# Two transformer layers on one core: the second layer's input projection in block products

### Which function is being tuned?

```python
def second_block(x, norm_w, w_in, ...):          # x: (1, 512, 1024), w_in: (1, 1024, 3584), float32
    ...
    xn = _rms(x, norm_w[l])
    h = jnp.einsum('bsd,de->bse', xn, w_in[l])
    qa, ka, va, ga, qr, kr, vr, gr = jnp.split(h, offsets, axis=-1)   # 512 512 512 512 256 256 512 512
    ...
    qa = _rms(qa.reshape(b, s, DA_HEADS, 2, DA_QK_DIM), q_norm_w[l])
    ka = _rms(ka.reshape(b, s, DA_HEADS, 2, DA_QK_DIM), k_norm_w[l])
    oa = _diff_attention(qa, ka, va, lam, slopes)
    oa = (_rms(oa, subln_w[l]) * (1.0 - lambda_init)).reshape(b, s, DA_WIDTH)
    ...
    orr = _bidirectional_retention(qr, kr, vr, ...).reshape(b, s, RET_WIDTH)
    mixed = jnp.concatenate([oa * jax.nn.silu(ga), orr * jax.nn.silu(gr)], axis=-1)
    x = x + jnp.einsum('bse,ed->bsd', mixed, w_out[l])
```

### What does the change do?

Six of the seven groups (all but the attention's values) are made in another way. A group's weights are taken as four blocks of 512x256 and the tokens as four blocks of 512x256; seven block products M1 to M7 (Strassen's, in Winograd's form) are made where eight were, each of 8 matmuls of 128x256. The four sums of weights (S1, S2, one in place, S4), each 128x1024, are made on GpSimd for every group; the four sums of tokens (T1 to T4), each 128x1024, once on VectorE. M1, M6, M7 and M4 accumulate in one bank, M5 and M3 in another and M2 in a third; ScalarE copies the first bank twice and the second once in each group, and VectorE adds those copies to make the four 256x256 pieces of the result. The sums stand in the ring's slots 8 to 11, so that the second layer's weights use slots 0 to 7 alone. The attention's gates are left without their sigmoid until after the attention, where they are turned by four sigmoids and multiplied in by four products; the retention's gates are turned from the summed pieces.

```diff
-        da_jobs = [t_job("w_in_2", t // 2, P * (t % 2), qkT[:, t, :], 4) for t in range(4)]
-        da_jobs += [t_job("w_in_2", 2 + t // 2, P * (t % 2), qkT[:, 4 + t, :], 5) for t in range(4)]
-        da_jobs = da_values + da_jobs
-        da_jobs += [v_job("w_in_2", 6 + c, 0, SW, 2 * i, gtok[:, 2 * i:2 * i + 2, SW * c:SW * c + SW], "silu")
-                    for c in range(2) for i in range(2)]
-        ret_jobs = [t_job("w_in_2", 8, P * t, qkT[:, t, :], scale=HD ** -0.5) for t in range(2)]
-        ret_jobs += [t_job("w_in_2", 9, P * t, qkT[:, 2 + t, :]) for t in range(2)]
-        ret_jobs += [v_job("w_in_2", 10 + c, 0, SW, 2 * i, vtok[:, 2 * i:2 * i + 2, SW * c:SW * c + SW])
-                     for c in range(2) for i in range(2)]
-        ret_jobs += [v_job("w_in_2", 12 + c, 0, SW, 2 * i, gtok[:, 2 * i:2 * i + 2, SW * c:SW * c + SW], "silu")
-                     for c in range(2) for i in range(2)]
+
+        groups = [dict(kind="T", parts=(0, 1), dst=qkT[:, 0:4, :], how="norm", g=4, scale=None),
+                  dict(kind="T", parts=(2, 3), dst=qkT[:, 4:8, :], how="norm", g=5, scale=None),
+                  dict(kind="V", parts=(6, 7), dst=gtok, how="plain", scale=None),
+                  dict(kind="T", parts=(8, 9), dst=qkT[:, 0:4, :], how="plain", scale=HD ** -0.5),
+                  dict(kind="V", parts=(10, 11), dst=vtok, how="plain", scale=None),
+                  dict(kind="V", parts=(12, 13), dst=gtok, how="silu", scale=None)]
+        Q_DA, K_DA, G_DA, QK_RET, V_RET, G_RET = range(6)
...
+        room_8 = ringf[:, 8 * 2048:12 * 2048]
+
+        def spare(at, n):
+            return room_8[:, at:at + n]
+
+        def quarter(at):
+            return spare(at, D).rearrange("p (k c) -> p k c", c=SW)
+        T1, T2, T4, S1, S2, S4 = (quarter(D * n) for n in range(6))
+        kept = [spare(6 * D + 512 * n, 512) for n in range(3)]
+        B11, B12, B21, B22 = (hT[:, 4 * k:4 * k + 4, SW * n:SW * n + SW] for k in range(2) for n in range(2))
+        T3 = B12
...
+        H1, H2 = 1, 2
+
+        def h0_of(G):
+            return bank[7 * (G % 2)]
...
+        def piece(G, name):
+            g = groups[G]
+            rows, cols = (int(c) - 1 for c in name[1:])
+            if g["kind"] == "T":
+                return g["dst"][:, 2 * rows:2 * rows + 2, SW * cols:SW * cols + SW]
+            return g["dst"][:, 2 * cols:2 * cols + 2, SW * rows:SW * rows + SW]
...
+        def pe_mean(pe, G, name):
+            n = norm_at(G, name)
+            pe.wait_ge(z_sq, NORM0 + n + 1)
+            if n >= 2:
+                pe.wait_ge(z_free, FREE0 + n - 1)
+            pe.matmul(bank[3 + n % 2][:, :], head_mean[:, :], sq[n % 2], start=True, stop=True).then_inc(z_mean, 1)
+
+        def pe_group(pe, G, after={}):
+            g = groups[G]
+            w0, w1 = (chunk("w_in_2", part) for part in g["parts"])
+
+            def multiply(name, a, b, to, first):
+                for half in range(2):
+                    own = slice(P * half, P * half + P)
+                    for k in range(4):
+                        left, right = (a[:, k, own], b[:, k, :]) if g["kind"] == "T" else (b[:, k, own], a[:, k, :])
+                        mm = pe.matmul(to[:, SW * half:SW * half + SW], left, right, start=(first and half == 0 and k == 0),
+                                       stop=(half == 1 and k == 3), skip_group_check=True)
+                mm.then_inc(z_done, 1)
+                if name in after:
+                    after[name]()
+            h0, h1, h2 = h0_of(G), bank[H1], bank[H2]
+            arrived(pe, "w_in_2", g["parts"][0])
+            arrived(pe, "w_in_2", g["parts"][1])
+            if G >= 2:
+                pe.wait_ge(g_z, summed(G - 2, "C21"))
+            multiply("M1", w0[:, 0:4, :], B11, h0, True)
+            if G >= 1:
+                pe.wait_ge(g_z, summed(G - 1, "C11"))
+            multiply("M2", w0[:, 4:8, :], B21, h1, True)
+            pe.wait_ge(g_s, 4 * G + 2)
+            pe.wait_ge(h_ok, TOKENS0 + 2)
+            pe.wait_ge(g_c, keeps(G, "M1"))
+            multiply("M6", S2, T2, h0, False)
+            if G >= 1:
+                pe.wait_ge(g_z, summed(G - 1, "C12"))
+            multiply("M5", S1, T1, h2, True)
+            pe.wait_ge(g_s, 4 * G + 3)
+            pe.wait_ge(h_ok, TOKENS0 + 3)
+            pe.wait_ge(g_c, keeps(G, "M1+M6"))
+            multiply("M7", w1[:, 0:4, :], T3, h0, False)
+            pe.wait_ge(g_s, 4 * G + 4)
+            pe.wait_ge(g_c, keeps(G, "M5"))
+            multiply("M3", S4, B22, h2, False)
+            pe.wait_ge(h_ok, TOKENS0 + 4)
+            pe.wait_ge(g_z, summed(G, "C22"))
+            multiply("M4", w1[:, 4:8, :], T4, h0, False)
+
+        def pool_group(pool, G):
+            w0, w1 = (chunk("w_in_2", part) for part in groups[G]["parts"])
+            arrived(pool, "w_in_2", groups[G]["parts"][0])
+            arrived(pool, "w_in_2", groups[G]["parts"][1])
+            if G >= 1:
+                pool.wait_ge(z_done, product(G - 1, "M5"))
+            pool.tensor_tensor(S1, w1[:, 0:4, :], w1[:, 4:8, :], ALU.add).then_inc(g_s, 1)
+            pool.wait_ge(g_s, 4 * G + 1)
+            pool.tensor_tensor(S2, S1, w0[:, 0:4, :], ALU.subtract).then_inc(g_s, 1)
+            pool.wait_ge(g_s, 4 * G + 2)
+            pool.tensor_tensor(w1[:, 0:4, :], w0[:, 0:4, :], w1[:, 0:4, :], ALU.subtract).then_inc(g_s, 1)
+            if G >= 1:
+                pool.wait_ge(z_done, product(G - 1, "M3"))
+            pool.tensor_tensor(S4, w0[:, 4:8, :], S2, ALU.subtract).then_inc(g_s, 1)
+
+        def act_keep(act, G, name):
+            n = K_OF[name] - 1
+            act.wait_ge(z_done, product(G, ("M1", "M6", "M5")[n]))
+            if G >= 1:
+                act.wait_ge(g_z, summed(G - 1, ("C11", "C12", "C22")[n]))
+            scale = groups[G]["scale"] if n < 2 else None
+            act.activation(kept[n], (bank[H2] if n == 2 else h0_of(G))[:, :], ACT.Copy,
+                           scale=1.0 if scale is None else scale).then_inc(g_c, 1)
...
+        def dve_sum(dve, G, name):
+            scale = groups[G]["scale"] if name in ("C11", "C12") else None
+            dve.wait_ge(z_done, product(G, {"C11": "M2", "C22": "M7", "C12": "M3", "C21": "M4"}[name]))
+            z = {"C11": bank[H1], "C22": h0_of(G), "C12": bank[H2], "C21": h0_of(G)}[name]
+            to = piece(G, name)
+            if name == "C21":
+                dve.tensor_copy(to, two(z[:, :])).then_inc(g_z, 1)
+                return
+            n = {"C11": 0, "C12": 1, "C22": 2}[name]
+            dve.wait_ge(g_c, 3 * G + n + 1)
+            if scale is not None:
+                dve.scalar_tensor_tensor(out=to, in0=two(z[:, :]), scalar=scale, in1=two(kept[n]), op0=ALU.mult,
+                                         op1=ALU.add).then_inc(g_z, 1)
+            else:
+                dve.tensor_tensor(to, two(z[:, :]), two(kept[n]), ALU.add).then_inc(g_z, 1)
+
+        def dve_normed(dve, link, G, name):
+            n = norm_at(G, name)
+            r, to = rr[n % 2], piece(G, name)
+            dve.wait_ge(z_r, R0 + n + 1)
+            refine_root_of(dve, link, r, bank[3 + n % 2][:, :], 1.0, sq[n % 2])
+            dve.scalar_tensor_tensor(out=to, in0=to, scalar=gain[:, groups[G]["g"]:groups[G]["g"] + 1], in1=two(r),
+                                     op0=ALU.mult, op1=ALU.mult).then_inc(z_free, 1)
...
                 pe.wait_ge(w_ok, n - O_MOBA + 1)
                 if n >= O_MOBA + 2:
                     pe.wait_ge(t_ok, n - 1)
+                if n == O_MOBA + 1:
+                    pe.wait_ge(g_z, summed(G_DA, "C21"))
...
                     difference(j - 1)
+                if j == 1:
+                    last_gates()
...
+                if n >= AFTER0:
+                    after = n - AFTER0
+                    if after in (2, 3):
+                        sp.wait_ge(main.y, NEXP)
                     elif after < 8:
                         sp.wait_ge(w1_used, 8 * NEXP)
+                    elif after < 10:
+                        sp.wait_ge(z_done, da_values[-1]["at"] + 1)
                     else:
-                        sp.wait_ge(*FREED[n - SLOTS])
+                        sp.wait_ge(z_done, product((after - 10) // 2, "M4"))
...
+            for G in (Q_DA, K_DA, G_DA, QK_RET):
+                pool_group(pool, G)
             pool.wait_ge(o_acc, O_DA)
             pool.wait_ge(s_bias, S_DA)
             pool.iota(ret_dist, pattern=[[448, 2], [1, 448]], base=-384, channel_multiplier=-1,
                       allow_small_or_imprecise_dtypes=True).then_inc(dist_ok, 1)
+            for G in (V_RET, G_RET):
+                pool_group(pool, G)
...
+
+            for G in (Q_DA, K_DA):
+                act_keep(act, G, "M1")
+                if G == K_DA:
+                    act_root(act, link, Q_DA, "C21")
+                act_square(act, G, "C11")
+                act_keep(act, G, "M1+M6")
+                act_root(act, link, G, "C11")
```

(188 more changed lines are left out.)

12 lines of the change are left out of this document (3 added, 9 removed).

### Where does the old version spend its time?

How to read it: one execution, slowest core, us unless ns; L and a number is a source line. 1 busy time by engine, 2 the same in 40 slices (tenths; PEclk the granted TensorE clock), 3 DMA queues, 4 the chain that set the end, 5 groups by cost and what they waited for, 6 DMA issues and landing times.

```text
span 1849.0 us, 31950 instructions
## 1 busy us (share of the span) xinstructions
PE 1750.0 (95%) x13256; PEld 800.8 (43%) x13256; DVE 658.7 (36%) x1615; ACT 385.3 (21%) x936; POOL 139.3 (8%) x209
## 2 busy tenths in 40 slices
PE   5999999999999989999999989999999889999998
PEld 3565546545333333333233323333333255565864
DVE  4468585513322312223223213222222233376130
ACT  2127522502111110111111111011111121262121
POOL 2020000000011010110101101011010000000000
PEclk9999999997999999999999999999999999999999
DMA  9912254125999999999999999999999892100001
GB/s 322 311 48 92 92 143 176 62 75 193 343 396 388 399 409 405 401 396 396 402 400 399 400 398 403 404 398 381 409 399 402 360 302 96 65 1 1 1 1 46
DMA packets 127387, 495.25 MB, mean 268 GB/s; under 512 B 22715, under 2 KB 64613, under 8 KB 78088
## 3 DMA queue, kind: packets, MB, share of 16 engines
q1 hardware_dynamic: 110608, 466.91, 64.9%
q0 software_dynamic: 11264, 19.27, 4.4%
q10 hardware_dynamic: 5368, 7.00, 1.0%
HBM read 481.08 MB, written 17.43 MB: 270 GB/s over the span
## 4 chain that ended last, share of the span: by engine, by line
PE 71%; DMA 21%; DVE 3%; issue 1%; SPq 1%; ACT 1%; POOL 0%; ACTq 0%; POOLq 0%; DVEq 0%
PE bank L1749 22%; DMA ring<-in_exp_w_dram 20%; PE bank L440 10%; PE bank L1772 10%; PE bank L453 8%; PE bank L986 6%; PE bank L642 1%; PE bank L653 1%; PE bank L633 1%; SPq L1125 1%; DMA arena<-in_x_dram 1%; PE bank L415 1%; PE bank L1737 1%; DVE arena L911 1%; PE bank L1946 1%
## 5 line engine op out<-in xcount | busy, mean ns | idle before, releaser
L1749 PE MATMUL bank<-ring,arena 128*32 128x512 f32 x5568 | 638.2, 599 | 27.2 <-DMA ring<-in_exp_w_dram 18.1
L1749 PEld LDWEIGHTS bank<-ring,arena 128*32 128x32 f32 x5568 | 170.8, 110 | 379.0 <-issue 328.9
L1772 PE MATMUL bank<-ring,arena 128*32 128x512 f32 (+1 forms) x3392 | 308.4, 516 | 18.9 <-DMA ring<-in_exp_w_dram 17.7
L1772 PEld LDWEIGHTS bank<-ring,arena 128*32 128x32 f32 x3392 | 109.5, 110 | 221.4 <-issue 174.3
L1437 ACT ACTIVATE arena<-bank,mod,small 128x96 f32<-128x96 f32 (+2 forms) x256 | 87.6, 424 | 545.1 <-PE bank L1737 545.1
L440 PE MATMUL bank<-hT,ring 128*128 128x512 f32 x448 | 199.1, 597 | 2.1 <-ACT hT L969 1.1
L2247 DVE COPY arena<-bank 128x8 f32<-128x8 f32 (+1 forms) x32 | 5.3, 165 | 362.8 <-PE bank L1722 352.9
L440 PEld LDWEIGHTS bank<-hT,ring 128*128 128x128 f32 x448 | 84.8, 191 | 105.0 <-issue 103.5
L453 PE MATMUL bank<-ring,hT 128*128 128x256 f32 (+1 forms) x640 | 127.2, 359 | 0.0
L2261 DVE TENSOR_TENSOR arena<-bank,arena 128x512 f32<-128x512 f32 x87 | 54.9, 684 | 193.0 <-PE bank L1749 193.0
L453 PEld LDWEIGHTS bank<-ring,hT 128*128 128x128 f32 x640 | 111.8, 190 | 17.0 <-issue 3.3
(11 more groups left out here) (424 smaller groups left out, 1572.6 us busy)
## 6 DMA issues: line engine op xcount, KB each, us to landing
ring<-in_exp_w_dram SPq DMA_DIRECT2D x384, 1024.0 KB, 27.0
ring<-in_ada_w_dram SPq DMA_DIRECT2D x24, 1024.0 KB, 13.0
ring<-in_w_in_dram SPq DMA_DIRECT2D x23, 1024.0 KB, 11.9
ring<-in_w_out_dram SPq DMA_DIRECT2D x4, 1024.0 KB, 4.9
arena<-in_x_dram ACTq DMA_DIRECT2D x1, 2048.0 KB, 18.1
ring<-in_w_in_dram SPq DMA_DIRECT2D x8, 256.0 KB, 5.1
ring<-in_w_out_dram SPq DMA_DIRECT2D x8, 256.0 KB, 5.6
ring<-in_w_out_dram SPq DMA_DIRECT2D x4, 512.0 KB, 7.1
```

The lines of the kernel that those rows point to most:

```text
L1749: mm = pe.matmul(bank[g][QUAD * c:QUAD * (c + 1), :].rearrange("p (h n) -> p h n", h=2), rowsT[:, k, QUAD * g:QUAD * (g + 1)], w[:, :, SW ...
L1772: mm = pe.matmul(bank[b][QUAD * c:QUAD * (c + 1), 0:width], rowsT[:, g, 2 * q + j, :], w[:, col:col + width], start=(q == 0 and j == 0), s ...
```

### What were the times without the change?

| | before |
|---|---|
| median of 3 runs | 1852.23 us |
| profiled execution: span | 1849.0 us |
| PE busy over the span | 1750.0 us (95%) |
| DVE busy | 658.7 us (36%) |
| ACT busy | 385.3 us (21%) |
| POOL busy | 139.3 us (8%) |
| second layer's projection, attention part | about 1505.7 to 1631.4 us |
| differential attention | 1632.8 to 1675.0 us |
| second layer's projection, retention part | 1675.4 to 1758.4 us |
| granted TensorE clock, 1539 to 1845 us | 1.00 |

### Faster or slower?

New time over old: 0.9932, so faster.

| | before | after |
|---|---|---|
| median of the timed runs | 1852.71 us (4 runs, 1851.52 to 1855.65) | 1839.64 us (4 runs, 1837.98 to 1841.57) |
| ratio after / before | | 0.9932, 95% interval 0.9916 to 0.9949 |
| profiled execution: span | 1849.0 us | 1839.8 us |
| start of the second layer's first values job | 1505.71 us | 1509.82 us |
| from there to the last transpose | 338.2 us | 325.2 us |

The kernel is 13.1 us faster, of 20.5 us forecast. In the profiled executions the second layer is 13.0 us shorter, the same. So stretches of the second layer are compared, not spans.

What follows compares the result with a forecast made beforehand. TensorE was taken to bound the kernel where the change acts: -20.8 (products) - 1.0 (gate wait) + 0.9 (first group) = -20.9 us, with 0.4 us for scattered waits, so 1852.2 - 20.5 = 1831.7 us, range 1828.5 to 1837.5.

Steps and rivals of the forecast that it cites:

- The main term: Six projection groups of the second layer: one product in eight removed, 3.46 us each, 20.8 us in all, directly from the path.
- the wait for the last gates: TensorE before the attention: of its 1.41 us wait for the last gate, about 1 us goes.
- The added wait at the first group: TensorE at the first group waits for VectorE's last value product, 0.7 us, plus 0.2 us of signals: 0.9 us added.
- The step that failed: Sums and copies cost time only if late; VectorE's 16.6 us and ScalarE's 9.5 us of passes per group were taken to fit.
- room of 6 us for each of GpSimd's adds: GpSimd's four weight sums per group: estimated 1.5 to 3 us an add, with room up to about 6 us each.
- The end of the projection: After the retention's gates: a 0.7 us copy stands where 0.54 us of wait stood, nothing net.
- a reading that was slightly off: Projection products on TensorE: a column was read as costing the same at width 256 as at 512.
- The rival named: GpSimd add takes about 10 us, so adds set five groups at 40 us, not 27.7: 1912 us; chance of slower 0.03.

### Why was the prediction right about the gain and wrong about its size?

**The main term held.** The prediction took one product in eight, 3.46 us, off each of six groups of 512 columns. The three groups ahead of the attention, with the wait for the last gates, are 11.44 us shorter, against 3 x 3.46 + 1.0 = 11.4 forecast. The retention's values take 24.18 us from their first product to the next group's, where each of the last two groups before took 27.63. The main cause of the measured 13.1 us is these products: six times 3.46 us are 20.8 us of TensorE's work that are gone.

**The added wait at the first group held.** 0.9 us were forecast for waiting on VectorE's last value product. TensorE is idle for 0.83 us there, and the stretch is 0.98 us longer. The profile names no releaser, but VectorE's row shows it, for TensorE goes on at 1544.79:

```profile
1544.00 0.69 DVE L731 TENSOR_TENSOR arena<-bank,small 128x512 f32<-128x512 f32 x1 [1.55 <-PE bank L455]
```

**The step that failed** is the one that let the copies and sums reach the time only if late, and then found them in time by counting busy microseconds: 16.6 us of passes for VectorE in a group, 9.5 us for ScalarE, room of 6 us for each of GpSimd's adds. The sum therefore had no more than 0.4 us for waits in all six groups, where one group alone lost 6.8 us. (One pass of the norm takes 0.75 us, above the 0.69 that the count called the most, and another 0.43; at their own lengths the passes are 15.8 us and not 16.6, so this isn't what failed.) The count was made for the normed groups ahead of the attention, and no product waits there for a sum or a copy after the first group's start. The retention's q and k group was not looked at. There the last product, M4, needs the bank from which VectorE makes the sum C22, and VectorE has other work in front of that sum: four rounds of the attention's norm and a decay exponent. In a kernel with the two delays below taken away (the first inverse root ahead of a copy on ScalarE, and GpSimd's adds held back), C22 was done 20.5 us into the group, and M4 started at 20.8 us, without a wait. So there were 0.3 us of room, and two things used it up:

- GpSimd's adds for the next group were let go when the fourth product was done, in the middle of VectorE's chain. VectorE's passes with two SBUF inputs then took up to 2.7 us in place of 0.69, 4.2 us in all. The adds themselves were as estimated, 2.35 us undisturbed (estimate 1.5 to 3), and TensorE waited for none of them; what they cost was VectorE's time. With the next group's adds cut to an eighth, M4 started 4.0 us earlier.
- ScalarE's first inverse root was queued behind the copy of the group's first product, which isn't done until 3.5 us into the group: 2.8 us on VectorE. With this order alone turned round, nothing was won (the stretch from the group's start to the retention's scores grew by 1.7 us), since the passes, now earlier, only met more adds. With it turned round and the adds held back, M4 started 6.8 us earlier and that stretch was 5.2 us shorter; the time was 0.9899 of before [0.9869, 0.9930] in place of 0.9932 [0.9916, 0.9949].

Together they hold M4 back by 6.8 us. The wait that the profile puts in front, 4.5 us of M3 for ScalarE's copy of M5, is not the cause: with that copy moved up, M3's wait was gone and the same stretch was 5.1 us longer.

**The rest of the miss is small.** The attention takes 0.34 us more, with a new wait of 0.38 us for VectorE whose cause stays open. The end of the projection, put at nothing net, costs 0.3 us: 0.88 us of wait stand ahead of two transposes that ran before the old wait of 0.54. About 0.7 us are scattered over the groups, where 0.4 us were set aside. Part of it is a reading that was slightly off: a column does not cost quite the same at both widths. From start to start, two products of 8 matmuls of 128x256 take 6.91 us and the old job of 8 matmuls of 128x512 took 6.87, so that the retention's q and k group, even without any wait, takes 24.28 us where 27.57 stood, 3.29 us less and not 3.46. The wait for the last gates went whole, 1.4 us in place of 1.0. All together, 20.8 + 1.4 - 1.0 - 0.7 - 0.34 - 6.8 - 0.3 = 13.1 us, and the traces have 13.0.

**The rival named was the wrong one.** It had GpSimd too slow for TensorE, at 10 us an add. GpSimd did cost most of the missing time, but by holding up VectorE's passes, at 2.35 us an add.

### What carries over to other kernels?

Count slack per wait, not per engine: write down, for the one instruction that the product waits for, all that stands ahead of it in its own engine's queue, and what each of those waits for in turn. Work given to GpSimd that reads SBUF is not free for VectorE even where it is early enough for its reader: each pass with two SBUF inputs can take as long as the add it meets (2.7 us here for 0.69), so let the adds go where VectorE works from a bank or is idle. And before a named wait is mended, look at what the next instruction waits for: clearing the 4.5 us wait alone made the stretch 5.1 us longer.

### What did the runs show of the hardware?

- VectorE and GpSimd took turns. While adds of 128x1024 ran back to back, each of VectorE's 128x512 passes with two SBUF inputs that directly followed a held one took 2.71 to 2.73 us in place of 0.69, and each add that such a pass ran into took 2.56 to 2.8 us in place of 2.35 (3.2 us behind the pass over 128x896). A pass over one column (128x1) took 1.55 us against 0.22. A pass over 128x896 with one such input and a scalar per partition (0.68 us alone) was held as well, for 2.65 and 2.77 us.
- The adds took 2.35 us undisturbed, and 2.31 to 2.43 us from start to start. The Trainium skill, "GPSIMD Engine Reference", section "3.1 Elementwise — side-by-side cycle accounting", has 4497 ns for twice the elements; half of it, 2.25 us, is an estimate from that figure of the Trainium skill, and the trace agrees within 5%.
- After TensorE had been idle for 4.5, 6.95 and 8.7 us the next product had a granted clock of 0.68, 0.71 and 0.53 and took 1.8, 1.4 and 3.1 us more; after idle times of 1.2 to 1.5 us it stayed at 1.00. So these three stalls cost a fifth to two fifths more than their own length, where what followed lay on the path.
